# Running the sample-tile attention interleaved with the first steps of the projection work, ahead of the prompt attention

### What is the reference?

```python
def trunk_layer(x, ...):                       # 4 layers, prompt and sample tokens, same weights
    h = x @ w_in                               # [u | v | q | k | v_attn | gate_A | gate_B]
    u  = gelu(h[..., O_U:O_V])
    va = layer_norm(gelu(h[..., O_V:O_Q]), ln_v_g, ln_v_b)
    q, k, v = ...                              # 16 heads of 64, 4 key/value heads
    if k_buf is None:                          # prompt
        y_a = sgu_prompt(u, va, w_s, b_s)      # u * (tril(W_s[g]) va_chunk + b_s)
        y_b = swa_prompt(q, k, v, bias, mask, sinks)       # blocks of 128, keys of this and the last block
    else:                                      # sample: 128 cached keys and 8 new ones a sequence
        y_a = sgu_sample(u, va, w_s, b_s)
        y_b = swa_sample(q, concat(k_buf, k), concat(v_buf, v), bias, mask, sinks)
    mix = (sigmoid(gate_A) * (y_a @ w_pa) + sigmoid(gate_B) * (y_b @ w_pb)) @ w_o
    x = layer_norm(alpha * x + mix)
    return layer_norm(alpha * x + (silu(x @ w_gate) * (x @ w_up)) @ w_down)
```

### What was edited?

The sample attention becomes a generator, `sample_gen`, that yields four times in each of its four rounds and once at its end (17 yields). It is stepped first, one step of `pre_gen` behind each of its steps. A barrier follows, at which PE, ACT and DVE wait for each other's last instruction, and then `attn_gen` is stepped with what is left of `pre_gen`. Nothing of the arithmetic changes, and passes without a sample tile keep their order.

```diff
-                ag_, pg_ = attn_gen(), pre_gen()
-                a_alive = p_alive = True
-                while a_alive or p_alive:
-                    ...
-                if has_sample and not os.environ.get('SKIP_SATT'):
+                def sample_gen():
                     ...
                         copy(ACT, KcT[:, :, :, :], bankT[:, :].rearrange("p (b g k) -> p b g k", b=4, g=2), (btkey,), ("KcT",))
+                        yield
                         ...
                         pe(mms, ["KcT", K("kT", sl), "qs_sb"], (sc_key, sn_key))
+                        yield
                         ...
                         copy(ACT, PTc_sb[:, :], bankT2[:, 0:512], (bt2key,), ("PTc_sb",))
+                        yield
                         ...
                         pe(mms, ("PTc_sb", f"Vc{bb}", "PTn_bd", K("V", sl)), okeys)
+                        yield
                     ...
+                    for _, k_ in OTs:
+                        resv.discard(int(k_[2:]))
+                    yield
+
+                def barrier():
+                    evs = [e for e in (last_ev(PE), last_ev(ACT), last_ev(DVE)) if e]
+                    for eng_ in (PE, ACT, DVE):
+                        trk.wait(eng_, trk.deps((), (), evs))
+
+                pg_ = pre_gen()
+                p_alive = True
+                if has_sample and not os.environ.get('SKIP_SATT'):
+                    sg_ = sample_gen()
+                    s_alive = True
+                    while s_alive:
+                        try:
+                            next(sg_)
+                        except StopIteration:
+                            s_alive = False
+                        if p_alive:
+                            try:
+                                next(pg_)
+                            except StopIteration:
+                                p_alive = False
+                    barrier()
+                ag_ = attn_gen()
+                a_alive = True
+                while a_alive or p_alive:
+                    ...                        # as before: one step of ag_, one of pg_
```

More of the change, by code:

```diff
@@ L883, in build_program @@
                             copy(DVE, dst, src, (bkey,), [K("ybT", gp * 4 + r, tl) for r in range(4)])
+                    for _, k_ in OTs:
[24 more added lines that the diff above has]
+                while a_alive or p_alive:
+                    if a_alive:
+                        try:
+                            next(ag_)
+                        except StopIteration:
+                            a_alive = False
+                    for _ in range(1):
+                        if p_alive:
+                            try:
+                                next(pg_)
+                            except StopIteration:
+                                p_alive = False
                 resv.clear()
```

### What did one profiled run look like?

How to read it: one execution, slowest core, us unless ns; L and a number is a source line. 1 busy time by engine, 2 the same in 40 slices (tenths; PEclk the granted TensorE clock), 3 DMA queues, 4 the chain that set the end, 5 groups by cost and what they waited for, 6 DMA issues and landing times.

```text
span 8022.6 us, 102952 instructions; the slowest of 8 cores (7993.0 to 8022.6 us)
## 1 busy us (share of the span) xinstructions
PE 5796.1 (72%) x33416; PEld 3149.0 (39%) x33416; DVE 3783.6 (47%) x8742; ACT 2561.0 (32%) x5017; POOL 637.3 (8%) x732
## 2 busy tenths in 40 slices
PE   2678687786767967886796787568766867595768
PEld 1344343343434433443443343334433433343334
DVE  1653644534275256337525633643374346425643
ACT  1531522413153136115314511531152126212620
POOL 0010010111000000100000010001000100100000
PEclk9789788787868978887897888779868987797779
DMA  8275284678625422722542273237214612552353
GB/s 156 32 97 65 39 120 62 91 96 113 98 32 85 58 41 33 106 37 32 85 58 43 32 103 71 41 41 107 37 30 64 94 27 40 84 64 37 46 78 54
DMA packets 778176, 527.74 MB, mean 66 GB/s; under 512 B 17809, under 2 KB 726546, under 8 KB 777266
## 3 DMA queue, kind: packets, MB, share of 16 engines
q0 software_dynamic: 749952, 429.96, 41.8%
q1 hardware_dynamic: 27698, 91.19, 4.1%
HBM read 937.90 MB, written 28.84 MB: 121 GB/s over the span
## 4 chain that ended last, share of the span: by engine, by line
PE 50%; DVE 25%; ACT 9%; issue 9%; DMA 5%; DVEq 1%; another core or an unknown queue 1%; SPq 1%; ACTq 0%; POOL 0%; POOLq 0%
PE pf L466 32%; PE pf L939 9%; DVE R L591 3%; DVE stA L594 3%; ACT R L608 3%; PE pf L902 3%; DVE x_tok L441 2%; DVE x_tok L443 2%; DVE R L621 2%; PE pf L550 2%; DMA ring<-w_up 1%; ACT L608 1%; PE pb L453 1%; DVEq L77 1%; DVE tmpv L416 1%
## 5 line engine op out<-in xcount | busy, mean ns | idle before, releaser
L466 PE MATMUL pf<-xT,ring 128*128 128x512 bf16 (+3 forms) x13744 | 2777.2, 361 | 89.7 <-DMA ring<-w_gate 30.2
L466 PEld LDWEIGHTS pf<-xT,ring 128*128 128x128 bf16 x13744 | 1346.8, 102 | 1423.4 <-issue 384.7
L929 DVE TENSOR_TENSOR R<-pf,gtmp 128x512 bf16<-128x512 f32 (+1 forms) x484 | 293.5, 606 | 1202.1 <-PE pf L466 1174.2
L453 PE MATMUL pb<-ident,scr2k 128*128 128x128 bf16 x1216 | 153.8, 307 | 827.2 <-ACT scr2k L301 504.0
L939 PE MATMUL pf<-R 128*128 128x512 bf16 x3256 | 704.7, 379 | 2.1 <-DVE R L929 2.0
L466 PE MATMUL pf<-R,ring 128*128 128x512 bf16 (+3 forms) x2816 | 587.4, 353 | 76.9 <-ACT gtmp L697 53.2
L608 ACT ACTIVATE R<-R,stA 128x256 bf16<-128x256 f32 x1120 | 568.6, 508 | 209.2 <-DVE stA L598 125.7
L925 ACT ACTIVATE gtmp<-pf 128x512 bf16<-128x512 f32 (+1 forms) x484 | 256.3, 530 | 1173.0 <-PE pf L466 1171.0
L301 ACT CAST scr2k<-x_tok 128x1024 bf16<-128x1024 f32 x152 | 159.0, 1046 | 1437.3 <-DVE x_tok L443 1069.9
L263 POOL DMA_DIRECT2D ring<-w_in x264 | 231.1, 877 | 4824.0 <-PE pf L466 3635.0
L583 PE MATMUL pf<-R 64*128 64x256 bf16 x1120 | 233.3, 328 | 473.9 <-DVE R L304 256.9
(11 more groups left out here) (134 smaller groups left out, 6014.6 us busy)
## 6 DMA issues: line engine op xcount, KB each, us to landing
ring<-w_in POOLq DMA_DIRECT2D x264, 512.0 KB, 7.5
ring<-w_gate POOLq DMA_DIRECT2D x132, 512.0 KB, 8.0
ring<-w_up POOLq DMA_DIRECT2D x132, 512.0 KB, 9.8
R<-w_down POOLq DMA_DIRECT2D x24, 2816.0 KB, 23.0
lnbuf<-lnp SPq DMA_DIRECT2D x72, 512.0 KB
ring<-w_pa POOLq DMA_DIRECT2D x48, 512.0 KB, 6.7
ring<-w_pb POOLq DMA_DIRECT2D x48, 512.0 KB, 8.1
ring<-w_o POOLq DMA_DIRECT2D x48, 512.0 KB, 8.6
```

The source lines that it names most:

```text
L453: pe([lambda t, c=c: t.transpose(out=bank[:, c * 128:(c + 1) * 128], in_=xbf[:, c * 128:(c + 1) * 128], identity=ident[:]) for c in range( ...
L466: pe([lambda t, kc=kc: t.matmul(bank[:, 0:ncol], lhsT=lhs_fn(kc), rhs=rhs(kc), start=(kc == 0), stop=(kc == 7)) for kc in range(8)], [slot ...
L929: op(DVE, lambda h, bank2=bank2, gb_=gb_, seg=seg, n=n, c=c: h.tensor_tensor(out=hT[:, c, cols(seg)], in0=bank2[:, 0:n], in1=gtmp[:, gb_, ...
```

### How fast was the old version?

| | before |
|---|---|
| time, median of 4 runs | 8316.01 us (8023.52 to 8678.96) |
| the profiled execution's own time | 8023.65 us |
| its span | 8022.6 us (cores: 7993.0 to 8022.6) |
| PE busy | 5796.1 us (72%) |
| PEld busy | 3149.0 us (39%) |
| DVE busy | 3783.6 us (47%) |
| ACT busy | 2561.0 us (32%) |
| POOL busy | 637.3 us (8%) |
| chain that ended last | PE 50%, DVE 25%, ACT 9%, issue 9%, DMA 5% |
| mean granted TensorE clock | 0.828 |

### What did the forecast say?

It took waits between in-order PE, DVE and ACT and lone attention as the price: 50 to 60 us plus 2 to 11, against a gain of 13 to 43, net 32 in four passes; 8316 + 130 = 8446 us, range 8110 to 8590.

### What happened to the run time?

Change in run time: +1.0%.

With the change the kernel took 1.0105 times the time of before (95% interval 1.0068 to 1.0142), so about 84 us more on 8023 us, where the prediction had 1.0156. The medians of all runs are 8306.16 us with the change (7 runs) and 8213.75 us before (10 runs, 8023.52 to 8678.96); both hold runs in which one die was granted a lower TensorE clock, and the ratio and what follows leave those out.

The account below looks back on a forecast made before the run.

Parts of the forecast that it names:

- only four of twelve passes change, and the lone 75 us of sample attention do not vanish: Passes with sample attention: removing its lone 75 us whole would save 300 us, but it takes partners from the prompt attention.
- in-order engines make the softmax of a round stand between two layer norms, with a gap of about 16 us: Sample rounds beside v steps: softmax waits for a layer norm, v matmuls behind its transposes, next layer norm behind both; about 16 us.
- the new phase takes 165 to 195 us: Start of a changed pass: about 133 us for seven v steps with sample, plus 30 to 60 for rounds with u steps.
- The two rounds beside u steps: Later part of the new phase: two more rounds and ten u steps, 20 to 25 us a round, 30 to 60 in all.
- that phase replaces 208 us (75 of lone sample attention, 95 of v steps, 38 of u steps): Stretches the new phase stands in for: lone sample attention, v phase and 5 units beside u steps; a gain of 13 to 43.
- 50 to 60 us of attention alone, and nothing else behind the new phase: End of the prompt attention: about nine units (18 steps) run without partners, 6 to 7 us each, where before everything overlapped.
- net 32 us a pass: Each of the four changed passes gets slower by 10 to 55 us, likeliest 32.
- the barrier, priced apart at about 6: Barrier and drain in a changed pass: 2 to 11 us, counted besides the new phase and lone attention.
- 8446 us: Whole kernel: the median of 8316 us plus 4 x 32 = 130 us, 1.6% slower.
- The strongest other side: Rounds fit wholly into idle PE and ACT time: new phase 120 us, lone attention 45, 40 us saved a pass, 8156 us.

### Why was the prediction right in its direction and off in its sum?

**The main cause.** The kernel became 1.05% slower because sample rounds and v or u projection steps, stepped in turn, hold each other up in program order. With the same order of stages, but the rounds run first and the same 18 projection steps after them, a pass took 366.9 us; stepped in turn it took 401.3. That is 34.4 us a pass, 138 us in four, more than the whole loss. Of this, 24.6 us hang on one position: with only the yield of each round moved ahead of the transposes of its softmax, the pass took 376.7 us and the whole kernel 8034 to 8044 us, level with before. The other 9.8 us have no run of their own.

**The account of a pass.** From 377.3 us before: sample attention ahead with nothing interleaved took 362.6 (-14.7); taking 18 projection steps from the attention and running them alone took 366.9 (+4.3); stepping them in turn with the rounds took 401.3 (+34.4). Sum +24.0, four times 96 us; the profiled spans differ by 97, the timed ratio gives about 84.

**Step: only four of twelve passes change, and the lone 75 us of sample attention do not vanish.** Right. They were gone as a stretch, and came back in others.

**Step: in-order engines make the softmax of a round stand between two layer norms, with a gap of about 16 us.** Right, in mechanism and size: 15.3 and 15.9 us in the pass that was read, and 9.4 us both times with the yield moved ahead of the transposes. The Trainium skill states the rule behind it on the page PSUM — Partial Sum Buffer, section "Engine vs sequencer instructions": the ScalarE and VectorE queues are strict FIFO, and matmuls start and complete in program order. The trace agrees: PE stood 24.7 us before four transposes, with 5.75 us of v matmuls behind them that started as soon as the transposes were out.

**Step: the new phase takes 165 to 195 us.** It took 192 (196.7 to the first attention scores, less the 4.3 these take by themselves), at the upper end. The two rounds beside u steps, put at 20 to 25 us, took 29 and 23. The forecast counted 17 projection steps in this phase; the loop takes 18.

**Step: that phase replaces 208 us (75 of lone sample attention, 95 of v steps, 38 of u steps).** This is the term that failed. In the pass read on core 0, what it replaces is 72 + 7 us of sample attention and step to gate_B, 112 of v steps and five eighths of the 56 us of u steps, 35: 226. On core 7, whose rows the forecast used, it is 220. The v steps were put at 95 us, where they took 112 and 104: the forecast's row of them starts at 5037 us, behind the 14.7 us in which the first layer norm of core 7 waits for its scale and shift (12.2 us on core 0), and its sum has no term for that wait. Issuing that load early in the otherwise unchanged kernel shortened the pass by 15.8 us, so the wait is a cost of before that work put in front can hide. The sample attention ahead with nothing interleaved had the gain whole, 14.7 us; the change keeps 4.4 of the 14.5 us of waiting.

**Step: 50 to 60 us of attention alone, and nothing else behind the new phase.** Attention alone took 49 us, just under the range; but the dense steps took 83 us instead of 73, as each now has a full attention step beside it. As a loss against before the two are small. With the sample rounds ahead in both, taking 18 steps from the attention and running them alone cost 85.6 us for the steps and took 81.3 us off the rest of the pass, 4.3 in all. The forecast had named lone attention as the main price; it is not.

**Step: net 32 us a pass.** 24 were measured. The stretches replaced were 18 us longer than counted. The phase lay 12 us over the middle of its range and the dense steps took 10 more, which worked the other way; lone attention was 6 us under its middle, and the barrier, priced apart at about 6, is within the 192. That these nearly offset is luck: the close total rests on terms that were further off.

**Step: 8446 us.** It was the median of the first four runs, 8316, plus 130. That median lay 102 us above the one of all ten runs, so the level was off by more than the change; as a ratio the forecast was 1.0156 against 1.0105 (1.0068 to 1.0142), just above the interval.

**The strongest other side** (rounds fit wholly into idle time, each pass saves 40 us) didn't happen. The shortest passes measured, 361.5 and 362.6 us, save 15 us, and they come from the wait for scale and shift, without interleaving.

**What stays open.** With the yield moved, stepping in turn still costs 9.8 us a pass against not doing so, and no run says of what. The traces show three candidates. ACT loads its function table 31 times a pass when stepped in turn and 24 times when not; seven loads of 1.28 us would be 9.0 us, if all of them stood in the chain. The first layer norm still waits 4.2 us in the mean for its scale and shift. And the second product of a round waits for DVE behind a layer norm (9.7 us from one layer norm to the next). Why the dense steps beside the rounds took 118 us was not taken apart either.

### What carries over to other kernels?

When two streams are stepped in turn on engines that go in order, ask at each switch whether what is issued next can run while the other stream's chain is under way. Here a switch ahead of the instructions that wait for the chain's end, instead of behind them, was worth 24.6 us a pass. Before pricing an overlap, time both streams run one after the other; here 159 us in sequence beat 192 in turn (each to the first attention scores, less 4.3). And look at what the first instruction of a stage waits for: issuing one load ahead of 32 small stores took 15.8 us off a pass, while the rearrangement of a whole stage brought none.

### What did the runs show of the hardware?

Prompt attention alone ran at about 6.2 us a unit. With a projection step beside each half of it a unit took 6.4 to 8.0 us (u steps, 7.0 in the mean) or 7.0 to 9.0 us (gating, 7.7), so these partners were nearly free; with dense steps it took 10.9.

The granted clock was 0.51 to 0.54 where attention or sample rounds ran alone or attention ran beside gating (near the lower of the two levels, 1.2 of 2.4 GHz), and 0.94 to 0.95 where it ran beside dense steps. It did not follow the busy time of PE that the profile gives: 45.2 of 55 us busy beside gating went with 0.54, 60.7 of 73 us beside dense steps with 0.95. No run here sets apart what the clock cost.

A switch of ACT's function table took 1.28 us and nothing more that shows: on the kernel with the moved yield, the instruction ahead of the load ended at 5049.24, the load ran from 5049.26 to 5050.54 and the gelu started at 5050.55. The change made 24 fewer loads than before (414 against 438 on the slowest core), and was slower all the same.
